# Attention stage: sample scores every second step, and the sample rows' value products inside the last eight steps instead of behind them

### What is the reference?

```python
for (w, d) in DILATED_PATTERNS:            # (128,1), (512,4), (2048,16)
    idx = q_idx[:, None] - jnp.arange(w // d + 1)[None, :] * d
    s = jnp.einsum('bqhd,bqkhd->bhqk', q_blk, k_all[:, idx]) * scale
    s = jnp.where(valid, s, -jnp.inf)
    lse = jax.nn.logsumexp(s, axis=-1)
    outs.append(jnp.einsum('bhqk,bqkhd->bqhd', jnp.exp(s - lse[..., None]), v_all[:, idx]))
    lses.append(lse)                       # merged by softmax(lses)
```

### Which lines change?

The sample scores start a row every second step. The softmax's pieces stand at steps 17 to 24. From step 27 (`PV_FROM = U + 3 - NB`) each step begins on TensorE with the columns of the sample row before and the value product of the next row; VectorE masks that row at the end of its step. All rows use bank 7, so a product waits until VectorE has masked the row before. Bank 2, free after the last RWKV group has been copied, takes the columns.

```
+        PV_FROM = U + 3 - NB
 ...
-                if s == 3 * NB + 6:
+                if s == 2 * NB + 6:              # ScalarE: sample exp
 ...
-                if s % 3 == 2 and s // 3 < NB:
-                    sample_products(s // 3)
-                if s and s % 3 == 0 and s // 3 <= NB:
-                    sample_scores(s // 3 - 1)
+                if s % 2 == 1 and s // 2 < NB:
+                    sample_products(s // 2)
+                if s and s % 2 == 0 and s // 2 <= NB:
+                    sample_scores(s // 2 - 1)
 ...                                     # VectorE, at the end of a step
+                if s >= PV_FROM:
+                    b = s - PV_FROM
+                    dve.wait_ge(sample_pv, b + 1)
+                    nc.vector.tensor_mul(own_v[:, b % 2, :], m.bank[7], own_mask).then_inc(own_kept, 1)
 ...                                     # TensorE
+            def sample_pv_of(b):
+                pe.wait_ge(vg_in[b % 4], 64 * (b // 4 + 1))
+                pe.wait_ge(sample_normed, 1)
+                if b:
+                    pe.wait_ge(own_kept, b)
+                for g in range(G):
+                    last = nc.tensor.matmul(m.bank[7][32 * g:32 * (g + 1), :], sc[:, b, :], vg[:, b % 4, g, :],
+                                            start=True, stop=True)
+                last.then_inc(sample_pv, 1)
+            def sample_ct_of(b):
+                pe.wait_ge(own_kept, b + 1)
+                if b == 0:
+                    pe.wait_ge(rwkv_copied, GROUPS)
+                for k in range(4):
+                    last = nc.tensor.matmul(m.bank[2][:, k * NB + b:k * NB + b + 1],
+                                            own_v[:, b % 2, k * P:(k + 1) * P], ones[:, 0:1], start=True, stop=True)
+                last.then_inc(sample_ct, 1)
             for s in range(U + 3):
+                if s > PV_FROM:
+                    sample_ct_of(s - PV_FROM - 1)
+                if s >= PV_FROM:
+                    sample_pv_of(s - PV_FROM)
 ...
-            for b in range(NB + 1):          # the stretch behind the loop
-                if b < NB:
-                    pe.wait_ge(vg_in[b % 4], 64 * (b // 4 + 1))
-                    if b >= 2:
-                        pe.wait_ge(own_kept, b - 1)
 ...
+            sample_ct_of(NB - 1)
```

More of the change, by code:

```diff
@@ L544, in attention @@
         GROUPS = 2 * RF
+        PV_FROM = U + 3 - NB
+        assert PV_FROM >= max(2 * NB + 9, GROUPS - 1)
         block = ctx.enter_context(nc.Block())
@@ L668, in _ @@
             for s in range(U + 3):
-                if s % 3 == 2 and s // 3 < NB:
-                    sample_products(s // 3)
-                if s and s % 3 == 0 and s // 3 <= NB:
-                    sample_scores(s // 3 - 1)
-                if s == 3 * NB:
+                if s % 2 == 1 and s // 2 < NB:
+                    sample_products(s // 2)
+                if s and s % 2 == 0 and s // 2 <= NB:
+                    sample_scores(s // 2 - 1)
+                if s == 2 * NB + 1:
                     sample_tops()
-                if s == 3 * NB + 5:
+                if s == 2 * NB + 5:
                     sample_centre()
-                if s == 3 * NB + 8:
+                if s == 2 * NB + 8:
                     sample_normalise()
@@ L708, in _ @@
             dve.wait_ge(sample_ct, NB)
-            nc.vector.tensor_copy(m.ct[:, 0:4, SEQ:TOK], m.bank[4][:, 0:4 * NB].rearrange("p (k b) -> p k b", k=4))
+            nc.vector.tensor_copy(m.ct[:, 0:4, SEQ:TOK], m.bank[2][:, 0:4 * NB].rearrange("p (k b) -> p k b", k=4))
         @block.tensor
@@ L723, in rwkv_columns @@
                 last.then_inc(rwkv_mm, 1)
-            for s in range(U + 3):
-                if s % 3 == 1 and s // 3 < NB:
-                    b = s // 3
+            def sample_pv_of(b):
[15 more added lines that the diff above has]
+                last.then_inc(sample_ct, 1)
+            for s in range(U + 3):
+                if s > PV_FROM:
+                    sample_ct_of(s - PV_FROM - 1)
+                if s >= PV_FROM:
+                    sample_pv_of(s - PV_FROM)
+                if s % 2 == 0 and s // 2 < NB:
+                    b = s // 2
                     if b == 0:
@@ L733, in _ @@
                                      stop=True).then_inc(q_spread, 1)
-                if s == 3 * NB + 7:
+                if s == 2 * NB + 7:
                     pe.wait_ge(sample_exp, 1)
@@ L767, in _ @@
                     rwkv_columns(s)
-            pe.wait_ge(top_done, U)
-            pe.wait_ge(sample_normed, 1)
-            pe.wait_ge(pt_copied, U)
-            for b in range(NB + 1):
-                if b < NB:
-                    pe.wait_ge(vg_in[b % 4], 64 * (b // 4 + 1))
-                    if b >= 2:
-                        pe.wait_ge(own_kept, b - 1)
[L776 to L785, removed]
+            sample_ct_of(NB - 1)
 CHUNK = 64
```

### What did one profiled run look like?

The page is one execution under the profiler, slowest core; times in us unless marked ns, Lnnn a source line. Parts: engine busy times, 40 slices in busy tenths (PEclk is TensorE's granted clock), DMA queues, the critical chain, the costliest instruction groups (busy, mean ns, idle before and its releaser), DMA issues.

```text
span 1886.5 us, 28326 instructions
## 1 busy us (share of the span) xinstructions
PE 1727.3 (92%) x10468; PEld 1304.2 (69%) x10468; DVE 1465.4 (78%) x1360; ACT 1040.1 (55%) x944; POOL 321.5 (17%) x216
## 2 busy tenths in 40 slices
PE   5999999866978938999999999999999999999995
PEld 2446776436863537888888888888888888888872
DVE  3643444467754466999999999999999999999985
ACT  3112222333310435777777777777777777777760
POOL 0000000004100000223223213223222222232110
PEclk8999999668997958999999999999999999999995
DMA  9684111300032176999999999999999999999963
GB/s 354 248 295 146 44 51 73 92 6 24 26 106 92 60 306 268 374 397 388 386 395 386 388 393 383 392 387 388 393 387 384 397 389 383 397 389 384 397 202 105
DMA packets 114009, 521.56 MB, mean 276 GB/s; under 512 B 14124, under 2 KB 16470, under 8 KB 78840
## 3 DMA queue, kind: packets, MB, share of 16 engines
q1 hardware_dynamic: 102140, 485.82, 65.7%
q0 software_dynamic: 9216, 33.56, 6.8%
q10 hardware_dynamic: 2588, 1.27, 0.3%
HBM read 490.72 MB, written 29.85 MB: 276 GB/s over the span
## 4 chain that ended last, share of the span: by engine, by line
PE 61%; issue 1%; DVE 1%; DMA 0%; ACT 0%; POOL 0%; ACTq 0%; PEldq 0%; POOLq 0%; DVEq 0%
PE banks L2242 38%; PE banks L2259 19%; PE banks L2216 3%; PE banks L2288 1%; PE banks L2232 1%; DMA ex_plain<-h_rows,small 0%; DVE weight_ring L2205 0%; ACT ex_plain L2098 0%; ACT ex_weights_hi L2079 0%; ACT ex_weights_hi L2072 0%; DVE weight_ring L2208 0%; DVE ex_rows_hi_lo L2143 0%; DVE ex_plain L2198 0%; ACT ex_rows_hi_lo L2083 0%; ACT ex_rows_hi_lo L2087 0%
## 5 line engine op out<-in xcount | busy, mean ns | idle before, releaser
L2134 DVE TENSOR_TENSOR ex_weights_lo<-weight_ring,ex_weights_hi 128x2048 fp32r<-128x2048 f32 x256 | 571.4, 2282 | 13.0 <-ACT ex_weights_hi L2072 13.0
L2072 ACT CAST ex_weights_hi<-weight_ring 128x2048 fp32r<-128x2048 f32 x256 | 487.2, 1913 | 107.0 <-PE banks L2259 69.0
L2242 PE MATMUL banks<-ex_weights_hi,ex_rows_hi_lo 128*128 128x512 f32 x2048 | 516.7, 394 | 2.7 <-DVE ex_rows_hi_lo L2143 1.8
L2242 PEld LDWEIGHTS banks<-ex_weights_hi,ex_rows_hi_lo 128*128 128x128 f32 x2048 | 381.2, 189 | 87.4 <-issue 6.8
L2139 DVE TENSOR_TENSOR ex_weights_lo<-weight_ring,ex_weights_hi 128x2048 fp32r<-128x2048 f32 x128 | 292.9, 2293 | 39.9 <-ACT ex_weights_hi L2079 39.9
L2079 ACT CAST ex_weights_hi<-weight_ring 128x2048 fp32r<-128x2048 f32 x128 | 244.9, 1916 | 101.1 <-PE banks L2242 101.1
L2242 PE MATMUL banks<-ex_weights_lo,ex_rows_hi_lo 128*128 128x512 f32 x1024 | 275.9, 391 | 0.0
L2259 PE MATMUL banks<-ex_weights_hi,ex_rows_hi_lo 128*128 128x512 f32 x1024 | 257.9, 394 | 3.2 <-ACT ex_weights_hi L2079 3.2
L2242 PEld LDWEIGHTS banks<-ex_weights_lo,ex_rows_hi_lo 128*128 128x128 f32 x1024 | 193.4, 189 | 41.6
L2259 PEld LDWEIGHTS banks<-ex_weights_hi,ex_rows_hi_lo 128*128 128x128 f32 x1024 | 191.4, 189 | 41.8 <-issue 3.4
L2259 PE MATMUL banks<-ex_weights_lo,ex_rows_hi_lo 128*128 128x512 f32 x512 | 137.6, 391 | 0.0
(11 more groups left out here) (376 smaller groups left out, 1844.8 us busy)
## 6 DMA issues: line engine op xcount, KB each, us to landing
weight_ring<-in_moe_w_gu SPq DMA_DIRECT2D x256, 1024.0 KB, 10.0
weight_ring<-in_moe_w_down SPq DMA_DIRECT2D x128, 1024.0 KB, 11.8
weight_ring<-in_w_ada SPq DMA_DIRECT2D x8, 2048.0 KB, 7.6
weight_ring<-in_w_in SPq DMA_DIRECT2D x6, 2048.0 KB, 16.8
weight_ring<-in_w_ada SPq DMA_DIRECT2D x8, 1024.0 KB, 15.9
weight_ring<-in_cache_k SPq DMA_DIRECT2D x24, 256.0 KB, 3.3
weight_ring<-in_cache_v SPq DMA_DIRECT2D x24, 256.0 KB, 3.9
arena<-in_x_prompt SPq DMA_DIRECT2D x8, 512.0 KB, 17.4
```

The lines of the kernel that those rows point to most:

```text
L2072: nc.scalar.copy(hi_of(i), raw_chunk(m, i)).then_inc(q["gu_hi"], 1)
L2134: V.tensor_sub(lo_of(i), raw_chunk(m, i), plain(hi_of(i))).then_inc(q["gu_lo"], 1)
L2242: last = T.matmul(m.bank[n], x[:, i, :], w[:, n * 512:(n + 1) * 512], start=False, stop=(i == GU - 1 and w is lo))
```

### How long did it take before?

| | |
|---|---|
| median of 3 runs | 1887.16 us (1884.81 to 1892.15) |
| profiled execution | 1888.3 us, span 1886.5 us |
| TensorE busy | 1727.3 us, 92% of the span |
| VectorE busy | 1465.4 us, 78% |
| ScalarE busy | 1040.1 us, 55% |
| granted TensorE clock, mean | 0.936 of full speed |

### What was expected?

The prediction took TensorE to bound the kernel where the change acts. Full-clock work, 0 to -1 us, and 7 us for a lower clock led to 1894 us, range 1884 to 1905.

### Did it help?

Slower: a run takes 1.1% more time than it did.

The changed kernel took 1904.89 us (median of 4 runs, 1904.58 to 1910.83) against 1888.49 us of the kernel before, measured beside it. The two medians lie 16.4 us apart, 0.87%; the ratio given for the two sets of runs is 1.0108, 95% interval 1.0086 to 1.013. Either way the changed kernel is slower.

The account below looks back on a forecast made before the run.

Parts of the forecast that it names:

- the sum at full clock: Loop end and stretch behind it: about 26 us of new work against 23.6 and 2.8 us saved, 0 to -1 us.
- the strongest way to a clearly slower kernel: Steps 28 on: the clock halves early in step 28 and stays there, adding some 20 us, 1907 us.
- The waits: Start of each new step: TensorE waits for VectorE's copy (0.29 us) and mask (0.69 us), with signals some 1.2 us.
- the old stretch: Value products and columns behind the loop in the kernel before: about 23.6 us at mean clock 0.64, which goes.
- The clock, the step that failed: Steps 27 to 34: about 29 us of TensorE work at a clock of 0.8 instead of 1 cost 7 us.
- the denser scores: Steps with RWKV columns: sample scores on VectorE, at 76.50 us, find room and neither cost nor bring anything.

### Why was the prediction wrong?

The prediction's likeliest time was 1894 us, some 7 us more than before, and it gave the most chance to a change within 0.5%. The kernel took 1904.89 us, 16.4 us (0.87%) more than before. That this still lies at the very end of the range of 1884 to 1905 us is luck: the clock cost twice the term given for it, and two smaller errors, at the start and in the sum at full clock, nearly cancel. The prediction had named what came close to happening as the strongest way to a clearly slower kernel, 1907 us: a clock that halves early in step 28 and stays there. It halved in step 29 and rose again at the end of step 33.

**The main cause.** With one bank for all sample rows, and with the columns at the head of the next step, TensorE waits at each step's start until VectorE has copied the last unit and masked the row. Those waits leave TensorE idle for 7.6 us, and with them its clock falls to its lower level, 1.2 GHz (granted 0.51 of full speed from 331.5 to 366 us). With a second bank and the columns one step later, which leaves the matmuls the same in number and size and lets TensorE go on, the granted clock was 1.00, the stretch behind the last RWKV group took 25.85 us in place of 47.82, and the kernel 1882.81 us. Of those 22.0 us, 14.6 us are matmuls that take longer at the lower clock (39.47 us busy against 24.88), and 7.4 us are idle time (8.35 us against 0.97).

**The waits.** The prediction put the wait for copy and mask at 1.2 us a step, as an estimate from 0.29 and 0.69 us. Measured: 7.6 us in seven steps, 1.1 us each. This was right.

**The sum at full clock.** The prediction called it even, 0 to -1 us. Take the 14.6 us off the changed stretch: 33.2 us, and 2.4 us for the first product (1.0) and the softmax sums with their wait (1.4), which now stand ahead of it: 35.6 us, against 39.5 us before. So -3.8 us; the direction was right, the size too small. The 39.5 us hold the old stretch's own lower clock (0.75 from the last RWKV group on), which is why the changed kernel's clock counts in full in the sum below.

**The clock, the step that failed.** The prediction gave TensorE a mean clock of 0.8 over 29 us of work, and 7 us for it. The granted clock of the stretch was 0.64, and it cost 14.6 us: 24.9 us of work took 39.5 us. The prediction named the one-column matmuls first and the waits as an addition. In these steps it is the waits that decide: one otherwise unused matmul of 1.07 us in each gap brought the clock to 1.00, with the same one-column matmuls, and took the stretch from 47.82 to 35.09 us. The Trainium skill ("TensorE: Matmul & The Clock Gate", section "A second HAM failure mode: psum-queue depth-cycling") describes a kernel in which TensorE idles briefly between groups of matmuls, often enough that its clock goes back and forth between its two levels. The trace agrees as to the brief idling, seven waits, the longest 1.3 us; but it shows one fall and one rise, with the clock at half from 331.5 to 366 us, and no repeated going back and forth.

**The start, which was left out.** The prediction said that the denser scores neither cost nor bring anything. For the steps that holds: with the scores and softmax alone moved, the stage took 202.26 us in the one trace, 0.8 us more than before, its own later start included (the median of those ten runs was 5.5 us more, of which the rest is open). But the first row's query spread moved from step 1, behind an RWKV group, to the head of step 0, where TensorE waits 5.1 us for a table that VectorE has not yet made. The last RWKV group ended 167.80 us after the stage's start, against 162.01 before and 164.4 with the moved 2.4 us: 3.4 us late. Of these, 2.4 us are the part of the wait that lies behind the stage's start, and 1.0 us is the lower clock that follows it (the spread took 2.07 us, and 1.12 us before). With that one spread put behind the first group the last group ended at 165.32 us, and the kernel took 1900.37 us, though in its trace the rest of the stage was 3.2 us longer.

**The new sum.** 3.4 us at the start, -3.8 us of the stretch at full clock, 14.6 us of clock: 14.2 us, against 14.1 us that the stage grew. The terms are a split of the same two windows, so that they add up confirms nothing by itself; that the clock's term hangs on the waits is shown by the two banks and by the filler. The remaining 2 us of the kernel's growth lie ahead of the stage, which began at 156.31 us instead of 154.32, behind code that the change doesn't touch.

### What carries over to other kernels?

When work moves from a stretch of its own into a pipeline, look at what TensorE waits for at each step's seam: a result that another engine makes at the end of the step should be used a step later, from a second bank. A wait of a microsecond in a step of about five costs more than itself if the clock falls. And a first instance that is moved one step ahead may lose the work that hid its wait.

### What did the runs show of the hardware that had not been expected?

In these steps short waits were enough. No wait of TensorE in the steps with the sample rows was longer than 1.3 us, and still the clock stood at half for some 34 us. A filler matmul in each of these waits, whose result nothing uses, made the kernel some 13 us faster than the changed kernel without it, with the clock at 1.00.

A busy TensorE can have the lower clock as well. In the old stretch of the kernel before, sample products and one-column matmuls alternated with no gap, and the window shows TensorE busy for all of it at 0.50:

```profile
344.00:352.00 8.00, 8.00 (x37) 3.98 (x33) 1.38 (x2) 0.00 (x0) 0.00 (x0) 0.50 0.09 35
```

So waits are not needed for the clock to fall. With the prompt's matmuls and the filler between them, the same pairs ran at 1.00. Which part of the mixture decides was not tried.
